# Attention values of two heads side by side on 64-column tiles, softmax sums on 32-column tiles once for two units

## The chip, the cores and the metric

The kernel runs on the 8 cores of one Trainium2 chip, as one program of which each core computes an eighth: one latent sample of 4096 tokens and four context prompts of 256 tokens. The metric is the device time in microseconds of the slowest core. The cores don't exchange data, so one core's trace shows the whole path.

## What is computed

One trunk layer: RMSNorm, an input projection, two attention mixers, a gated merge, an MLP and a final RMSNorm. The change lies in the two mixers. Mixer A is grouped-query attention over 512 context keys and 4096 latent keys, mixer B a neighbourhood attention over 8 grid rows of keys and the 512 context keys:

```python
# mixer A, per block of queries
s = jnp.einsum('bqgrd,bkgd->bgrqk', qblk, k).astype(jnp.float32) * scale
p = jax.nn.softmax(s, axis=-1).astype(v.dtype)
return jnp.einsum('bgrqk,bkgd->bqgrd', p, v)
# mixer B, per grid row: local scores with a bias, context scores, one softmax
p = jax.nn.softmax(jnp.concatenate([s_loc, s_ctx], axis=-1), axis=-1).astype(v.dtype)
o = jnp.einsum('bhqn,bnhd->bqhd', p[..., :n_loc], vr.reshape(b, n_loc, h, dh))
return o + jnp.einsum('bhqk,bkhd->bqhd', p[..., n_loc:], ctx_v)
# merge
m = jax.nn.sigmoid(ga) * (a_o @ w_br_a) + jax.nn.sigmoid(gb) * (b_o @ w_br_b)
```

Both mixers have 8 heads of 64 channels. A softmax is computed as exp, then a sum over the keys, then a division of the summed values.

## The kernel before

Four stages follow each other: projections (to about 500 us of the trace), the context prompts' attention (to about 708 us), eight rounds of latent attention with the merge woven in (to about 2576 us, and the last two merges to 2695 us), and the MLP. All instructions are written by hand, engine by engine, in function `mixers()`; nothing is reordered by a scheduler, and semaphores hold the engines together.

The work of attention is a list of **units** (`flat`). A unit is a block of 128 keys against 512 queries (256 for prompts) for one pair of heads. Units come in **passes** over the keys of one mixer and one head pair j: the first and the last unit of a pass carry the flags `first` and `last`. A latent round has four A passes of 36 dense units, together the A sweep, and four B passes of 9 units: 4 dense context units, 4 local units (each four key blocks of 128 against 128 queries, with a bias added by an identity matmul) and 1 odd unit (64 queries per block). A prompt pass has 2 units.

- TensorE, `pe`: for step n it issues `front(n)`, the scores of unit n, then the merge's pieces that the table `place` puts at n, then `back(n - 2)`, the values of unit n - 2. `front` (line 1104) multiplies 64 channels of each head on its own half of the array's rows, two matmuls side by side, into two of four score banks; so `front(n)` waits until ScalarE has done unit n - 2. `back` (line 1159, local 1165, odd 1170) multiplies with the stationary operand `[values | ones]` of head 0 and `[ones | values]` of head 1, 128 rows by 128 columns: bank 4 gathers head 0's values on partitions 0 to 63 and its sums, each 64 times, on 64 to 127, bank 5 the same for head 1 with the halves exchanged. The ones lie between the values of two heads in `LB`, `VA` and `VAp`.
- ScalarE, `act` (line 1252): one exp per unit over both heads' 1024 scores, into one of six `PT` buffers; for the even merge pieces a tanh of 512 columns behind it (line 1242).
- The merge's pieces (`piece`, lines 1206 and 1215), 40 per round: in each A pass seven places with 12, 8, 4, 8, 4, 8 and 4 matmuls of 128 rows, 128 columns and 512 moving columns (offsets 2, 8, 13, 18, 23, 28, 33), in each B pass 16 such matmuls at offset 2. They use banks 6 and 7.
- VectorE, `dve`: `finalize` at the end of each pass: four copies out of banks 4 and 5 (lines 1273 to 1276), the last of which frees the banks (`s_o`), a reciprocal of the sums (1278) and the product (1283) into `AOA` or `AOB`, which SyncE stores. For the merge pieces it also drains banks 6 and 7, after the `finalize` that stands ahead of them.
- SyncE, `sp`, loads queries, keys, values and the merge's weights, and waits on `s_pv`, the count of finished `back` units, for buffers; ScalarE waits on it as well, six units behind.

Of the kernel before, what the change touches and what calls it, by code (L numbers as in the profile page):

```python
# [6 lines left out]
F32 = mybir.dt.float32  # L7
BF16 = mybir.dt.bfloat16
AF = mybir.ActivationFunctionType
ALU = mybir.AluOpType  # L10
# [52 lines left out]
def build():  # L63
# [699 lines left out]
    def mixers():  # L763
# [24 lines left out]

        flat = [(qi,) + u for qi in range(nt) for u in units(qi)]
        N = len(flat)  # L790
        begin = [min(n for n in range(N) if flat[n][0] == qi) for qi in range(nt)] + [N]

        def pair_rows(qi, p):
# [8 lines left out]
        def odd_pairs(qi):  # L802
            return [p for p in range(4) if 2 <= 4 * (qi - 4) + p <= 29]
# [15 lines left out]
        with ExitStack() as st:  # L819
            def sb(name, shape, dt):  # L820
                return sbuf(st, name, shape, dt)

            def sm(name):
                return sem(st, name)
# [6 lines left out]
            AOB = sb("AOB", [128, 4, 512], BF16)  # L831
            oT = sb("oT", [128, 512], F32)
            rs = sb("rs", [128, 512], F32)
            hTm = sb("hTm", [128, 8, 512], BF16)
            AOm = sb("AOm", [128, 8, 512], BF16)
            MT = sb("MT", [128, 8, 512], BF16)
# [19 lines left out]
            s_qk = sm("a_scores")  # L856
            s_exp = sm("a_probs")
            s_pv = sm("a_probs_used")
            s_o = sm("a_out_copied")
            s_rc = sm("a_sums_inverted")  # L860
            s_norm = sm("a_out_normed")
            s_aoa = sm("a_outA_stored")
# [223 lines left out]
            def pe(e):  # L1086
# [53 lines left out]
                def back(n, hp):  # L1140
                    qi, m, j, what, first, last = flat[n]
                    T = seqs[qi][2]
                    e.wait_ge(s_exp, n + 1)
                    if first and hp >= 1:
                        e.wait_ge(s_o, hp)
                    if n == begin[4] + 144:
                        e.wait_ge(s_one, 1)
                        e.wait_ge(s_cv, 128)
                    for h in range(2):
                        bo = ps[4 + h]  # L1150
                        P = PT[n % NPT]
                        vs = slice(64 * h, 64 * h + 128)
                        if what[0] == "dense":
                            kt = what[1]
                            if m == "A":
                                V = (VAp if qi < 4 else VA)[:, kt, vs]
                            else:
                                V = LB[:, kt + (4 if qi < 4 else 0), j, vs]
                            mm = e.matmul(bo[:, 0:T], lhsT=V, rhs=P[:, h, 0:T], start=first, stop=last,  # L1159
                                          skip_group_check=True)  # L1160
                        elif what[0] == "local":
                            p = what[1]
                            k0 = pair_rows(qi, p)[0]
                            for b in range(4):
                                mm = e.matmul(bo[:, p * 128:(p + 1) * 128], lhsT=LB[:, ring(k0 + b), j, vs],
                                              rhs=P[:, h, b * 128:(b + 1) * 128], start=False, stop=last,
                                              skip_group_check=True)
                        else:
                            for i, p in enumerate(odd_pairs(qi)):
                                mm = e.matmul(bo[:, p * 128 + 64:(p + 1) * 128],  # L1170
                                              lhsT=LB[:, ring(pair_rows(qi, p)[0] + 4), j, vs],
                                              rhs=P[:, h, i * 64:(i + 1) * 64], start=False, stop=last,
                                              skip_group_check=True)
                    mm.then_inc(s_pv, 1)

                def piece(g, c):
                    if R.before((g, c)):
# [40 lines left out]
                    mm.then_inc(R.full, 1)  # L1218

                hp = 0  # L1220
                for n in range(N + 2):
# [8 lines left out]
                e.wait_ge(s_o, HP)  # L1230
                for g, c in tail:
                    piece(g, c)

# [22 lines left out]
                    gate(g, c)  # L1256

            def dve(e):
                e.memset(LB[:, 0:4, :, 64:128], 1.0).then_inc(s_one, 1)
# [6 lines left out]
                def finalize(n, hp):  # L1266
                    qi, m, j, what, first, last = flat[n]
                    T = seqs[qi][2]
                    b0, b1 = ps[4], ps[5]
# [429 lines left out]
```

## Time and profile before

| | us |
|---|---|
| Median of 3 runs | 3915.55 (3914.37 to 3919.11) |
| The profiled execution | 3912.55 |
| Its span on the slowest core, core 4 | 3910.6 |
| Spans of the 8 cores | 3889.9 to 3910.6 |
| TensorE busy in the span | 3442.8 |
| ScalarE busy | 2026.8 |
| VectorE busy | 1293.5 |

The span runs from a core's first instruction to its last. Busy TensorE means that some matmul is in flight; ends of matmuls are modelled, so lengths are read from the distance of starts. Times of a place are us from the start of the span. PEclk is the granted TensorE clock: 1.00 is 2.4 GHz, 0.50 is 1.2 GHz. Two matmuls of one `front` start within a few ns of each other; the timeline shows them as one row "x2".

### The profile page before, as it was taken

What the parts mean: (1) busy time and instruction counts of PE and PEld (TensorE: products, weight loads), DVE (VectorE), ACT (ScalarE), POOL (GpSimd) and SP (SyncE); (2) the same over time, 40 slices, a digit from 0 to 9 for tenths busy, and PEclk for the clock granted to TensorE, in tenths of its full rate; (3) what the DMA queues carried; (4) which work ended last, traced back from release to release, by engine and by line L of the source; (5) the groups of instructions that cost most, each with busy time, mean ns of one, the idle gap of its engine ahead of it and who ended that gap; (6) DMA issues with size and microseconds to landing.
All of it is one profiled execution on the core that took longest, in us unless ns stands there. A gap on an engine that the chain in (4) does not pass through costs nothing. (4 is left out here: it accounts for less than half of the span.)

```text
span 3910.6 us, 60926 instructions; the slowest of 8 cores (3889.9 to 3910.6 us)
## 1 busy us (share of the span) xinstructions
PE 3442.8 (88%) x20756; PEld 1649.2 (42%) x21052; DVE 1293.5 (33%) x1635; ACT 2026.8 (52%) x2805; POOL 962.8 (25%) x851
## 2 busy tenths in 40 slices
PE   2999933499999999999999999996699999999999
PEld 0444410123233232323323232343467667766765
DVE  1466656214223242422324142242123222222322
ACT  1555522477877878777787877731133223322321
POOL 2588831001010010100101010023133333333332
PEclk7999955799999999999999999998899999999999
DMA  9964389982122131212213021245411101100110
GB/s 151 225 179 152 131 123 145 162 118 87 52 90 68 44 106 41 95 55 87 71 44 106 33 95 49 77 143 166 147 41 44 39 28 44 44 33 33 60 44 22
DMA packets 152022, 339.42 MB, mean 87 GB/s; under 512 B 41464, under 2 KB 84088, under 8 KB 148400
## 3 DMA queue, kind: packets, MB, share of 16 engines
q1 hardware_dynamic: 92992, 288.71, 22.7%
q0 software_dynamic: 58736, 46.80, 10.3%
q8 instruction: 183, 3.00, 0.3%
q14 instruction: 111, 0.91, 0.1%
HBM read 290.99 MB, written 116.44 MB: 104 GB/s over the span
## 5 line engine op out<-in xcount | busy, mean ns | idle before, releaser
L1252 ACT ACTIVATE PT<-P 128x1024 bf16<-128x1024 f32 (+2 forms) x1504 | 1405.3, 1009 | 614.4 <-PE P L1104 577.8
L1159 PE MATMUL P<-PT,VA 128*128 128x512 bf16 x2240 | 680.8, 383 | 11.0 <-issue 10.1
L1483 PE MATMUL P<-h2d,W 128*128 128x256 bf16 x5120 | 565.7, 273 | 43.7 <-ACT rl L1540 36.5
L1496 PE MATMUL P<-W,UT 128*128 128x512 bf16 x2500 | 552.5, 379 | 3.2
L1540 ACT ACTIVATE rl<-P 128x512 f32<-128x512 f32 x320 | 189.2, 592 | 695.7 <-PE P L1483 636.0
L1483 PEld LDWEIGHTS P<-h2d,W 128*128 128x128 bf16 x5120 | 502.3, 98 | 108.0 <-issue 44.4
L1104 PE MATMUL P<-QA,KTA 64*128 64x512 bf16 x2304 | 451.2, 384 | 63.8 <-ACT PT L1252 62.1
L1063 POOL TENSOR_TENSOR MT<-mmA,mmB 128x512 bf16<-128x512 f32 x80 | 101.3, 1267 | 1533.3 <-DVE mmB L1294 1533.3
L1496 PEld LDWEIGHTS P<-W,UT 128*128 128x128 bf16 x2560 | 249.7, 98 | 293.3
L1104 PEld LDWEIGHTS P<-QA,KTA 64*128 64x128 bf16 x2304 | 124.4, 93 | 560.2 <-issue 558.9
L1206 PE MATMUL P<-hTm,wF 128*128 128x512 bf16 x1055 | 258.5, 384 | 32.3 <-DMA wF<-wFd 26.1
L1450 POOL TENSOR_TENSOR UT<-rl 128x512 bf16<-128x512 f32 x160 | 194.0, 1212 | 375.1 <-ACT rl L1540 375.1
L1294 DVE SCALAR_TENSOR_TENSOR mmB<-sg,P 128x512 f32<-128x512 f32 x80 | 55.0, 687 | 672.3 <-PE P L1206 672.3
L1278 DVE RECIPROCAL rs<-rs 128x512 f32<-128x512 f32 (+1 forms) x96 | 270.7, 2820 | 10.2 <-DVE oT L1276 0.5
L1581 DVE TENSOR_TENSOR UT<-rl 128x512 bf16<-128x512 f32 x160 | 144.1, 901 | 361.6 <-ACT rl L1540 296.6
L1159 PEld LDWEIGHTS P<-PT,VA 128*128 128x128 bf16 x2304 | 147.4, 97 | 270.1 <-issue 224.6
L1594 DVE TENSOR_TENSOR x<-P,G 128x512 f32<-128x512 f32 x80 | 55.3, 691 | 501.1 <-PE P L1496 501.1
L1458 POOL TENSOR_TENSOR x<-x,x1d 128x512 f32<-128x512 f32 x80 | 101.1, 1264 | 420.4 <-DVE x L1594 420.4
L1294 DVE SCALAR_TENSOR_TENSOR mmA<-sg,P 128x512 f32<-128x512 f32 x80 | 54.9, 687 | 422.1 <-PE P L1206 378.6
L1069 POOL TENSOR_TENSOR xm<-tt,xm 128x512 f32<-128x512 f32 x80 | 99.8, 1267 | 355.3 <-DVE tt L1302 342.1
L1159 PE MATMUL P<-PT,LB 128*128 128x512 bf16 (+1 forms) x320 | 96.3, 387 | 79.7 <-DVE oT L1276 79.7
L1206 PEld LDWEIGHTS P<-hTm,wF 128*128 128x128 bf16 x1088 | 96.6, 98 | 159.0 <-issue 62.7
(163 smaller groups left out, 3388.0 us busy)
## 6 DMA issues: line engine op xcount, KB each, us to landing
wF<-wFd SPq DMA_DIRECT2D x72, 768.0 KB, 4.3
X<-xm SPq DMA_DIRECT2D x40, 512.0 KB, 2.8
x1d<-X SPq DMA_DIRECT2D x20, 1024.0 KB, 4.9
p_xt<-xs SPq DMA_DIRECT2D x32, 512.0 KB, 4.0
xm<-xs SPq DMA_DIRECT2D x32, 512.0 KB, 4.3
ys<-x SPq DMA_DIRECT2D x32, 512.0 KB, 2.6
p_wm<-w_mod POOLq DMA_DIRECT2D x12, 1024.0 KB, 24.6
HT<-p_hT SPq DMA_DIRECT2D x10, 1024.0 KB, 6.0
```

The lines of the kernel that those rows point to most:

```text
L1063: e.tensor_tensor(out=MT[:, f, :], in0=mm2[0][:, :], in1=mm2[1][:, :], op=ALU.add).then_inc(s_mt, 1)
L1104: mm = e.matmul(ps[s + h][:, 0:T], lhsT=K, rhs=Q[r, j, 0:T], start=True, stop=True, skip_group_check=True)
L1159: mm = e.matmul(bo[:, 0:T], lhsT=V, rhs=P[:, h, 0:T], start=first, stop=last, skip_group_check=True)
L1206: mm = e.matmul(b[:, :], lhsT=wF[k][:, w0 + i, :], rhs=x[:, i, :], start=i == 0, stop=i == n - 1, skip_group_check=True)
L1252: e.activation(out=PT[n % NPT][:, :, 0:w], in_=P8[:, s:s + 2, 0:w], func=AF.Exp).then_inc(s_exp, 1)
L1278: e.reciprocal(out=rs[:, 0:T], in_=rs[:, 0:T]).then_inc(s_rc, 1)
L1294: e.scalar_tensor_tensor(out=mm2[k][:, :], in0=sg[G % 2][:, :], scalar=1.0, in1=b[:, :], op0=ALU.add, op1=ALU.mult).then_inc(R.out["dve"], 1)
L1450: e.tensor_tensor(out=UT[:, fp * 2:fp * 2 + 2, :], in0=rv, in1=rv, op=ALU.mult).then_inc(s_ut["pool"], 1)
L1483: mm = e.matmul(ps[b][:, e2 * 256:(e2 + 1) * 256], lhsT=W1[:, c, f * 128:(f + 1) * 128], rhs=h2T[k][:, c, :], start=c == 0, stop=c == 7, s ...
L1496: mm = e.matmul(ps[b][:, :], lhsT=UT[:, f, s * 128:(s + 1) * 128], rhs=W2[:, f, hh * 512:(hh + 1) * 512], start=f == 0, stop=f == 31, skip ...
L1540: e.activation(out=rl[fp % 2][:, :], in_=ps[R.bank(("u", i, fp))][:, :], func=AF.Relu).then_inc(R.out["act"], 1)
L1581: e.tensor_tensor(out=UT[:, fp * 2:fp * 2 + 2, :], in0=rv, in1=rv, op=ALU.mult).then_inc(s_ut["dve"], 1)
```

## The change

The values of the two heads go side by side: `back` now takes only 64 value columns as the stationary operand, for head h on column tile h of 64 (`tile_position=(0, 64 * h)`), and both heads write to bank 4, head 0 to partitions 0 to 63 and head 1 to 64 to 127. The sums are computed apart by a new function `sums(n, hp)`, called behind every second `back` of a pass (and behind its last one), for the one or two units since the last call: a tile of ones, 128 by 32, is the stationary operand on column tile t = 2h + (unit's index mod 2) of 32, and the four tiles write to four groups of 32 partitions of bank 5. For local units each head issues its four matmuls, and then the other head. `s_pv` is now counted by `sums`, by one or two units at a time, and a new `s_po` by the last `back` of a pass. In `finalize` one copy of 128 partitions takes the values out and signals `s_o`; four copies of 32 partitions take the sums with neighbouring groups exchanged into `rt`, a fifth takes them in place into `rs` and signals `s_sc`, for which the first `sums` of the next pass waits; an addition of `rs` and `rt` is new ahead of the reciprocal. The ones in `LB` are no longer filled.

```diff
@@ def back(n, hp) @@
-                        bo = ps[4 + h]
+                        r = slice(64 * h, 64 * h + 64)
+                        bo = ps[4][r, :]
-                        vs = slice(64 * h, 64 * h + 128)
+                        vs = slice(128 * h, 128 * h + 64)
+                        tp = (0, 64 * h)
...
-                                          skip_group_check=True)
-                    mm.then_inc(s_pv, 1)
+                                              skip_group_check=True, tile_position=tp)
+                    if last:
+                        mm.then_inc(s_po, 1)
+
+                def sums(n, hp):
...
+                    k = index[n] % 2
+                    if index[n] < 2 and hp >= 1:
+                        e.wait_ge(s_sc, hp)
+                    for u in range(n - k, n + 1):
+                        what = flat[u][3]
+                        for h in range(2):
+                            t = 2 * h + index[u] % 2
+                            bo = ps[5][32 * t:32 * t + 32, :]
+                            P = PT[u % NPT]
+                            tp = (0, 32 * t)
+                            if what[0] == "dense":
+                                mm = e.matmul(bo[:, 0:T], lhsT=ones[:, :], rhs=P[:, h, 0:T], start=index[u] < 2,
+                                              stop=last, skip_group_check=True, tile_position=tp)
+                            elif what[0] == "local":
+                                p = what[1]
+                                for b in range(4):
+                                    mm = e.matmul(bo[:, p * 128:(p + 1) * 128], lhsT=ones[:, :],
+                                                  rhs=P[:, h, b * 128:(b + 1) * 128], start=False, stop=last,
+                                                  skip_group_check=True, tile_position=tp)
...
+                    mm.then_inc(s_pv, k + 1)
@@ pe @@
                         back(n - 2, hp)
+                        if index[n - 2] % 2 or flat[n - 2][5]:
+                            sums(n - 2, hp)
@@ finalize @@
-                    e.wait_ge(s_pv, n + 1)
+                    e.wait_ge(s_po, hp + 1)
                     if hp >= 1:
                         e.wait_ge(s_norm, hp)
-                    e.tensor_copy(out=rs[0:64, 0:T], in_=b0[64:128, 0:T])
-                    e.tensor_copy(out=rs[64:128, 0:T], in_=b1[0:64, 0:T])
-                    e.tensor_copy(out=oT[0:64, 0:T], in_=b0[0:64, 0:T])
-                    e.tensor_copy(out=oT[64:128, 0:T], in_=b1[64:128, 0:T]).then_inc(s_o, 1)
+                    e.tensor_copy(out=oT[:, 0:T], in_=ps[4][:, 0:T]).then_inc(s_o, 1)
+                    e.wait_ge(s_pv, n + 1)
+                    for t in range(4):
+                        e.tensor_copy(out=rt[32 * t:32 * t + 32, 0:T], in_=ps[5][32 * (t ^ 1):32 * (t ^ 1) + 32, 0:T])
+                    e.tensor_copy(out=rs[:, 0:T], in_=ps[5][:, 0:T]).then_inc(s_sc, 1)
+                    e.wait_ge(s_sc, hp + 1)
+                    e.tensor_tensor(out=rs[:, 0:T], in0=rs[:, 0:T], in1=rt[:, 0:T], op=ALU.add).then_inc(s_sd, 1)
```

On TensorE's queue in an A pass, around the merge piece at offset 13 (four matmuls, `AOm`) and the units behind it. Line 1104 (now 1112) is `front`, 1159 (now 1168) `back`, 1206 (now 1246) the merge piece, 1201 the dense `sums`; the sizes are those of the written region. Before:

```order
L1104 MATMUL P<-QA,KTA 128x512 x2
L1206 MATMUL P<-AOm,wF 128x512 x4
L1159 MATMUL P<-PT,VA 128x512 x2
L1104 MATMUL P<-QA,KTA 128x512 x2
L1159 MATMUL P<-PT,VA 128x512 x2
L1104 MATMUL P<-QA,KTA 128x512 x2
L1159 MATMUL P<-PT,VA 128x512 x2
L1104 MATMUL P<-QA,KTA 128x512 x2
```

And of the changed kernel:

```order
L1201 MATMUL P<-PT,ones 32x512 x4
L1112 MATMUL P<-QA,KTA 128x512 x2
L1168 MATMUL P<-PT,VA 64x512 x2
L1112 MATMUL P<-QA,KTA 128x512 x2
L1246 MATMUL P<-AOm,wF 128x512 x4
L1168 MATMUL P<-PT,VA 64x512 x2
L1201 MATMUL P<-PT,ones 32x512 x4
L1112 MATMUL P<-QA,KTA 128x512 x2
L1168 MATMUL P<-PT,VA 64x512 x2
L1112 MATMUL P<-QA,KTA 128x512 x2
L1168 MATMUL P<-PT,VA 64x512 x2
```

One `sums` row of four matmuls now stands behind every second `back`; `front`, piece and `back` keep their places.

On the same queue in a B pass, from the third local unit's bias on: line 1116 (now 1124) is the bias of a local unit, 1122 (1130) its scores, 1128 and 1135 (1136 and 1143) the odd unit's, 1165 (1174) the local `back`, 1206 of the changed kernel the local `sums`. Before:

```order
L1116 MATMUL P<-BT,idb 128x512 x2
L1122 MATMUL P<-QB,KTB 128x128 x8
L1165 MATMUL P<-PT,LB 128x128 x8
L1116 MATMUL P<-BT,idb 128x512 x2
L1122 MATMUL P<-QB,KTB 128x128 x8
L1165 MATMUL P<-PT,LB 128x128 x8
L1128 MATMUL P<-BT,idb 128x128 x2
L1135 MATMUL P<-QB,KTB 128x64 x4
L1165 MATMUL P<-PT,LB 128x128 x8
L1104 MATMUL P<-QB,KTB 128x512 x2
```

And of the changed kernel:

```order
L1124 MATMUL P<-BT,idb 128x512 x2
L1130 MATMUL P<-QB,KTB 128x128 x8
L1174 MATMUL P<-PT,LB 64x128 x8
L1124 MATMUL P<-BT,idb 128x512 x2
L1130 MATMUL P<-QB,KTB 128x128 x8
L1174 MATMUL P<-PT,LB 64x128 x8
L1206 MATMUL P<-PT,ones 32x128 x16
L1136 MATMUL P<-BT,idb 128x128 x2
L1143 MATMUL P<-QB,KTB 128x64 x4
L1174 MATMUL P<-PT,LB 64x128 x8
L1112 MATMUL P<-QB,KTB 128x512 x2
L1174 MATMUL P<-PT,LB 64x128 x8
```

Behind each second local `back` stand 16 short matmuls with the ones.

## Rows read from the trace of the kernel before

**Rows 1.** The page: instructions and busy time by engine, and TensorE's granted clock in 40 slices.

```profile
PE 3442.8 (88%) x20756; PEld 1649.2 (42%) x21052; DVE 1293.5 (33%) x1635; ACT 2026.8 (52%) x2805; POOL 962.8 (25%) x851
...
PEclk7999955799999999999999999998899999999999
```

**Rows 2.** Stretches: length, busy PE, PEld, DVE, ACT, POOL; clock, DMA share, GB/s.

```profile
1198.60:1375.90 177.30, 167.33 (x767) 50.92 (x781) 38.19 (x40) 142.69 (x161) 9.95 (x8) 1.00 0.17 55
1375.90:1428.40 52.50, 51.30 (x470) 25.12 (x478) 32.35 (x32) 34.60 (x37) 10.16 (x9) 1.00 0.37 123
500.00:714.00 214.00, 59.99 (x265) 16.27 (x267) 123.48 (x193) 42.45 (x68) 43.50 (x58) 0.51 1.04 140
```

**Rows 3.** By tile QA in one round, by tile QB over six: first and last start.

```profile
L1104 PE MATMUL P<-QA,KTA x288: 372/386/388, 1198.6 to 1375.0; 64*128 64x512 bf16 x144
...
L898 SPq DMA_DIRECT2D QB<-QBd x6: 319/319/320, 1198.2 to 2347.0; - x6
```

**Rows 4.** Waits in one A sweep: engine, tile, line, releaser: total us, times, longest.

```profile
ACT PT L1252 <- PE P L1104: 34.4, 29, 2.5
...
PE P L1104 <- ACT PT L1252: 7.8, 17, 0.5
```

**Rows 5.** Timeline of TensorE in an A pass: start, length, then the instructions.

```profile
1504.05 0.39 PE L1104 MATMUL P<-QA,KTA 64*128 64x512 bf16 x2
1504.37 0.11 PEld L1159 LDWEIGHTS P<-PT,VA 128*128 128x128 bf16 x2 [0.23 <-issue]
1504.37 0.60 PE L1159 MATMUL P<-PT,VA 128*128 128x512 bf16 x2
...
1504.91 0.39 PE L1104 MATMUL P<-QA,KTA 64*128 64x512 bf16 x2
...
1507.23 1.90 PE L1206 MATMUL P<-hTm,wF 128*128 128x512 bf16 x8
...
1508.96 0.59 PE L1159 MATMUL P<-PT,VA 128*128 128x512 bf16 x2
...
1509.49 0.39 PE L1104 MATMUL P<-QA,KTA 64*128 64x512 bf16 x2
```

**Rows 6.** Timeline of ScalarE in the same pass.

```profile
1503.74 4.85 ACT L1252 ACTIVATE PT<-P 128x1024 bf16<-128x1024 f32 x5 [0.58 <-PE P L1104]
1510.04 1.02 ACT L1252 ACTIVATE PT<-P 128x1024 bf16<-128x1024 f32 x1 [1.45 <-PE P L1104]
1510.96 0.59 ACT L1242 ACTIVATE sg<-P 128x512 f32<-128x512 f32 x1
```

**Rows 7.** Timeline of TensorE in a B pass: dense and local units.

```profile
925.99 0.61 PE L1159 MATMUL P<-PT,LB 128*128 128x512 bf16 x2
926.43 0.59 PE L1116 MATMUL P<-BT,idb 128*128 128x512 bf16 x2
...
930.00 0.39 PE L1104 MATMUL P<-QB,KTB 64*128 64x512 bf16 x2
930.32 0.62 PE L1165 MATMUL P<-PT,LB 128*128 128x128 bf16 x8
930.88 0.39 PE L1104 MATMUL P<-QB,KTB 64*128 64x512 bf16 x2
```

**Rows 8.** Timeline of VectorE and TensorE between prompt passes.

```profile
602.41 1.75 DVE L1278 RECIPROCAL rs<-rs 128x256 f32<-128x256 f32 x1 [0.46 <-DVE oT L1276]
...
604.27 0.43 DVE L1283 TENSOR_TENSOR AOB<-oT,rs 128x256 bf16<-128x256 f32 x1
...
604.80 0.43 DVE L1273 COPY rs<-P 64x256 f32<-64x256 f32 x1
...
606.63 1.75 DVE L1278 RECIPROCAL rs<-rs 128x256 f32<-128x256 f32 x1
...
606.67 0.58 PE L1159 MATMUL P<-PT,VAp 128*128 128x256 bf16 x2 [2.79 <-DVE oT L1276]
```

**Rows 9.** Waits from the prompts to the first sweep.

```profile
PE P L1159 <- DVE oT L1276: 136.1, 29, 29.4
...
DVE AOB L1283 <- DMA AOBd<-AOB: 42.7, 2, 27.1
...
PE P L1206 <- DMA wF<-wFd: 26.1, 1, 26.1
```

**Rows 10.** Groups by line and shape in latent rounds: count, busy us, mean ns.

```profile
L1278 DVE RECIPROCAL rs<-rs 128x512 f32<-128x512 f32 x51 | 171.0, 3353 | 5.2
...
L1276 DVE COPY oT<-P 64x512 f32<-64x512 f32 x51 | 35.4, 694 | 0.7
```

More of the change, by code:

```diff
@@ L790, in mixers @@
         N = len(flat)
+        index = [0] * N
+        for n in range(1, N):
+            index[n] = 0 if flat[n][4] else index[n - 1] + 1
         begin = [min(n for n in range(N) if flat[n][0] == qi) for qi in range(nt)] + [N]
@@ L833, in mixers @@
             rs = sb("rs", [128, 512], F32)
+            rt = sb("rt", [128, 512], F32)
+            ones = sb("ones32", [128, 32], BF16)
             hTm = sb("hTm", [128, 8, 512], BF16)
@@ L858, in mixers @@
             s_pv = sm("a_probs_used")
+            s_po = sm("a_out_summed")
             s_o = sm("a_out_copied")
+            s_sc = sm("a_sums_copied")
+            s_sd = sm("a_sums_added")
             s_rc = sm("a_sums_inverted")
@@ L1172, in back @@
                                               rhs=P[:, h, i * 64:(i + 1) * 64], start=False, stop=last,
-                                              skip_group_check=True)
-                    mm.then_inc(s_pv, 1)
+                                              skip_group_check=True, tile_position=tp)
+                    if last:
+                        mm.then_inc(s_po, 1)
+                def sums(n, hp):
+                    qi, m, j, what, first, last = flat[n]
+                    T = seqs[qi][2]
+                    k = index[n] % 2
[16 more added lines that the diff above has]
+                                                  rhs=P[:, h, b * 128:(b + 1) * 128], start=False, stop=last,
+                                                  skip_group_check=True, tile_position=tp)
+                            else:
+                                for i, p in enumerate(odd_pairs(qi)):
+                                    mm = e.matmul(bo[:, p * 128 + 64:(p + 1) * 128], lhsT=ones[:, :],
+                                                  rhs=P[:, h, i * 64:(i + 1) * 64], start=False, stop=last,
+                                                  skip_group_check=True, tile_position=tp)
+                    mm.then_inc(s_pv, k + 1)
                 def piece(g, c):
@@ L1220, in pe @@
                 hp = 0
+                e.wait_ge(s_one, 1)
                 for n in range(N + 2):
@@ L1227, in pe @@
                         back(n - 2, hp)
+                        if index[n - 2] % 2 or flat[n - 2][5]:
+                            sums(n - 2, hp)
                         if flat[n - 2][5]:
                             hp += 1
-                e.wait_ge(s_o, HP)
+                e.wait_ge(s_sc, HP)
                 for g, c in tail:
@@ L1258, in dve @@
             def dve(e):
-                e.memset(LB[:, 0:4, :, 64:128], 1.0).then_inc(s_one, 1)
+                e.memset(ones[:, :], 1.0).then_inc(s_one, 1)
                 e.wait_ge(s_g1, 32)
@@ L1268, in finalize @@
                     T = seqs[qi][2]
-                    b0, b1 = ps[4], ps[5]
-                    e.wait_ge(s_pv, n + 1)
+                    e.wait_ge(s_po, hp + 1)
                     if hp >= 1:
                         e.wait_ge(s_norm, hp)
-                    e.tensor_copy(out=rs[0:64, 0:T], in_=b0[64:128, 0:T])
-                    e.tensor_copy(out=rs[64:128, 0:T], in_=b1[0:64, 0:T])
-                    e.tensor_copy(out=oT[0:64, 0:T], in_=b0[0:64, 0:T])
-                    e.tensor_copy(out=oT[64:128, 0:T], in_=b1[64:128, 0:T]).then_inc(s_o, 1)
+                    e.tensor_copy(out=oT[:, 0:T], in_=ps[4][:, 0:T]).then_inc(s_o, 1)
[5 more added lines that the diff above has]
+                    e.tensor_tensor(out=rs[:, 0:T], in0=rs[:, 0:T], in1=rt[:, 0:T], op=ALU.add).then_inc(s_sd, 1)
+                    e.wait_ge(s_sd, hp + 1)
                     e.wait_ge(s_o, hp + 1)
```

2 lines of the change are left out of this document (removed).

## The prediction

> **What bounds the kernel now.** I read the page's engine rows first: TensorE is busy for 88% of the span, ScalarE for 52% [rows 1]. Then the windows of the stages that the change touches. In an A sweep TensorE is busy for 167.3 of 177.3 us and ScalarE for 142.7; in the B part of a round TensorE is busy for 51.3 of 52.5 us and ScalarE for 34.6; in both the granted clock is 1.00, the 2.4 GHz level [rows 2]. A round takes (2347.0 - 1198.2) / 5 = 229.8 us, and there are eight [rows 3]. So B is TensorE's. A is less plain: there ScalarE stands idle for 34 us, 29 times, nearly one time for each of the 28 places of merge pieces, while TensorE waits for ScalarE 17 times, 7.8 us in all [rows 4]. The two alternate, since only two pairs of score banks lie between them: during a piece ScalarE runs dry, and between pieces it sets the pace.
>
> **The pace of each, from the timelines.** A dense step without a piece takes TensorE 1504.91 - 1504.05 = 0.86 us: 0.32 from `front` to `back`, 0.54 from there to the next `front` [rows 5]. A stream of 512 columns takes 0.216: the piece of eight needs 1508.96 - 1507.23 = 1.73 [rows 5]. The two score matmuls share the array, one stream, so 0.32 is 0.216 + 0.10, and 0.54 is two streams + 0.10. The 0.10 is a gap wherever the array goes from half rows to full rows or back. From piece to `back`, both full rows, there is none (1.73 is eight streams); nor is there from a dense `back` to the bias matmul, 926.43 - 925.99 = 0.44 for two streams [rows 7]. ScalarE takes 4.85 us for five exps, 0.97 each, and 0.59 for a tanh [rows 6]. Both are more than 0.86, apart from pieces.
>
> **A sweep: what goes and comes.** `back` falls from two streams to one where the two column tiles run side by side; the sums add one stream of four tiles per two units. Each change of how the array is cut costs one gap, if the columns' cut costs what the rows' cut does. A step without sums is then 0.32 + 0.32 = 0.64 us, one with sums 0.96, mean 0.80 against 0.86. Between pieces that is worth nothing: ScalarE needs 0.97 [rows 6], before and after. At a piece P the time goes by TensorE from one `front` to the next: before 0.32 + P + 0.53 [rows 5]. Now a gap comes between piece and `back`: 0.32 + P + 0.10 + 0.22 + 0.10, which is 0.11 less; where sums follow, 0.32 more on top, which is 0.21 more. The order shows that the pieces of 12, 8, 8 and 8 have no sums behind them and the three of 4 have. So per pass -4 x 0.11 + 3 x 0.21 = +0.2 us, four passes +0.8.
> The loads of the extra tiles: the trace has no column tile. Nearest rows: the second of two loads delays its matmul by 0.01 (0.60 for two matmuls, of which one is modelled as 0.38, so starts 0.22 apart against 0.216) [rows 5]; the two loads overlap, 0.11 for both. Lower bound 0; upper bound a whole load with nothing over it, 0.10. I take 0.01 per extra tile, since the rows show loads hidden: 144 x 0.01 + 72 x 0.03 = 3.6 us of TensorE, of which a third, near the pieces, counts: +1.2. **A sweep: +2 us.**
>
> **B part: what goes and comes.** Here each stream counts. A local `back` is eight matmuls of 128 columns, 930.88 - 930.32 = 0.56 with a gap, so 0.056 each [rows 7]. Before, a pass streams 4 x 0.43 (dense) + 4 x 8 x 0.056 + 8 x 0.05 (odd) = 3.9 us of `back`. Now the dense ones take 4 x 0.216. The local ones come head by head: four in a row on one tile, so only the fourth and the fifth can overlap, 4 x 7 x 0.056; the odd 7 x 0.05; together 2.8. Sums: 2 x 0.216 dense, two calls of 16 short matmuls of which 13 follow one another, 2 x 13 x 0.056, and 7 x 0.05 odd: 2.2. That is 5.0, +1.1 per pass. Gaps per pass: five bias matmuls now follow a column cut instead of full rows, five calls of sums, one piece ahead of `back`: 11 x 0.10 = +1.1. Loads some +0.1. Nothing covers any of this, TensorE being busy for 98% there [rows 2]. +2.3 per pass, **B part: +9 us.**
>
> A rule of the Trainium skill speaks to the gaps: by TensorEngine Tiling (Array Packing), Tiling Modes, changing the mode, not just the tile, drains TensorE. By that rule, the trace agrees where the rows are cut (0.10), and the columns' cuts would cost the like; without it the sum is that of the first rival below.
>
> **Prompts.** VectorE paces them: from one reciprocal to the next 606.63 - 602.41 = 4.22 us, and TensorE's values wait for its last copy [rows 8]. The copies cost by columns, not partitions: 0.43 for 64 partitions, as the product's 0.43 for 128 [rows 8]. Six copies replace four and an addition and a semaphore step come in: 2 x 0.43 + 0.43 + 0.1 = +1.4 per pass, at most 32 x 1.4 = 44 us. Values wait for one copy instead of four now, but that frees nothing while VectorE is the pace. What covers it: 42.7 us of waiting for a store of AOB and 26.1 us of waiting for the merge's weights at the first sweep [rows 9], with the DMA engines fully taken (share 1.04 [rows 2]) by transfers that don't depend on VectorE. I take +5, bounds -5 and +44.
>
> **VectorE in rounds.** A `finalize` costs 4 x 0.69 + 3.35 + 0.69 = 6.8 us before [rows 10] (the product priced as a copy), and 8.9 with three more operations. A B pass lasts 13.1 us, an A pass 44, and the two merge drains add 1.4: it fits. The new wait of the first `sums` on `s_sc` (five copies behind the last `sums`, 3.5 us) is covered in rounds by `front`, the piece of 12 or 16 matmuls (2.6 or 3.5 us) and two `back`s. `s_pv` now comes up to a unit later; ScalarE is six units away.
>
> **Sum.** 8 x (2 + 9) + 5 = +93 us on the profiled execution's 3912.55: 4006. The median of the runs shown lies 3.0 above that execution: 4009, I say **4010 us**.
>
> **The rivals.**
> *No gap between cuts with full rows* (piece, bias, values and sums follow freely): for it speaks that full rows follow full rows without one in every row I have [rows 5, 7]; against it, that all of those have the same columns. Pieces without sums then gain 0.22, those with sums come out even: -0.9 per pass, and with loads A is -3 us; B is 4 x (1.1 + 0.1) = +5. 8 x 2 + 5 = +21: 3937. Chance 0.15.
> *The loads of column tiles don't hide.* The nearest row for a load is 0.11 for two [rows 5]. At 0.10 for each extra one, dense steps average 0.32 + 0.42 + 0.62 / 2 = 1.05, above ScalarE's 0.97; a sweep is then 144 x 1.05 + 192 streams of pieces (41.5) + 28 gaps = 195, +18. In B the 68 short matmuls that follow one another cost 0.10 instead of 0.056 (+3.0 per pass), dense ones +1.0, with the 2.3: +25 per part. 8 x 43 + 5 = +349: 4265. Half the price of the loads gives 4135; tiles that don't run side by side at all (each unit then 0.22 for the second value stream and 0.32 for the sums' other three) give some +550. Chance 0.17 for over 4085.
> The Trainium skill, TensorEngine Tiling (Array Packing), Restrictions, says that column tiling turns off Fast Weight Load; the Trainium skill, TensorE: Matmul & The Clock Gate, LDWEIGHTS, gives a load as its columns divided by 1.2 GHz, so 53 ns for 64 and 27 for 32, an estimate by those pages that no row here shows: 144 x 0.05 + 72 x 0.08 = 13 us of TensorE per sweep, a third of it counting, and 1 in B, would give 4040.
> *Faster than before*: no gap between full-row cuts, and short matmuls of different tiles do overlap though they are issued head by head. From that point a local `back` takes 4 x 0.056 and 16 short sums the same 8 x 0.056 per call at most half: B streams 3.0 instead of 3.9, -0.9 per pass, -28 in all, A -24, prompts +5: 3865. Against it: starts in the trace keep program order. Chance 0.11; it decides from where B's +1.1 per pass of streams turns negative.
> *A lower clock*, from a TensorE that does less at a time: the prompts, busy for 60 of 214 us, stand at 0.51, and the A sweep, busy for 94%, at 1.00 [rows 2]. After the change it would be busy for some 90%; I give it under 0.03, within the slow tail.
>
> **How the numbers follow.** Forecast (gaps as at the rows' cut, loads mostly hidden, 3960 to 4085) 0.55; no gap 0.15, of it 0.02 faster, 0.04 the same; faster rival 0.11; slow tail 0.19. A measurement of this kernel can tell 0.2%, some 8 us, from no change. Faster 0.13, same 0.05, slower 0.82. The range leaves out the faster rival and the far end of the tail: 3910 to 4140.
>
> **What the new profile would show.** Starts from `back` to the next `front`: 0.32 for values alone, 0.64 with sums; 0.22 would mean no gap, 0.4 and more that loads show. B parts of 61 us against 52.5, A sweeps of 179 against 177, still 28 or so spells in which ScalarE runs dry. Two value matmuls with starts within 0.01 to 0.02; if they are 0.2 apart, the tiles don't overlap and all is off. Prompt reciprocals 5.6 apart, and a shorter wait for the merge's weights. The forecast is wrong if the short matmuls of sums run side by side, if the clock row leaves 1.00 in the rounds, or if the delay of the prompts reaches the first sweep whole.

## The result: slower by 1.3%, and the profile after

The changed kernel takes 3965 us where the kernel before takes 3914 to 3919: a ratio of 1.0128, 95% interval 1.0110 to 1.0145. The median of its four timed executions, 4140.7 us, says little, since in two of them all four cores of one die showed a lower granted clock; all whole times here are from executions without that (a single one where a run below has one time and no interval), and traces are read on core 4. The forecast was 4010 us with a range of 3910 to 4140: the direction and the range hold, the size does not quite, +53 us on the profiled executions (3965.23 against 3912.55) where +93 was forecast. And the three parts of the sum came out very unlike each other.

First the page after, which answers to [rows 1]: busy time by engine, and the clock in slices.

```profile
PE 3446.9 (87%) x24684; PEld 1686.5 (43%) x24988; DVE 1460.5 (37%) x1923; ACT 2031.0 (51%) x2805; POOL 963.4 (24%) x851
...
PEclk6999955799999999999999999998799999999999
```

TensorE issues 3928 more matmuls and is busy for 4 us more. VectorE is busy for 167 us more. The clock row is the old one to a digit or two.

The windows that answer to [rows 2]: an A sweep, a B part, the prompts; length, then busy PE, PEld, DVE, ACT, POOL, clock, DMA share, GB/s.

```profile
1459.90:1639.10 179.20, 166.10 (x1076) 56.06 (x1088) 46.12 (x52) 142.87 (x161) 11.17 (x9) 1.00 0.17 55
1639.10:1693.10 54.00, 52.61 (x640) 23.91 (x648) 40.27 (x44) 34.70 (x37) 8.96 (x8) 1.00 0.34 119
500.00:731.00 231.00, 58.99 (x385) 20.53 (x383) 154.87 (x273) 39.98 (x66) 43.58 (x58) 0.51 1.04 138
```

An A sweep is 1.8 us longer, a B part 1.5, and the first sweep starts at 731.0 instead of 708.4. By tile, as in [rows 3]: the last line's first and last start, over five, give the round.

```profile
L1112 PEld LDWEIGHTS P<-QA,KTA x2304: 92/92/102, 731.0 to 2569.9; 64*128 64x128 bf16 x192
...
L906 SPq DMA_DIRECT2D QB<-QBd x6: 319/320/320, 1226.8 to 2391.7; - x6
```

(2391.7 - 1226.8) / 5 = 233.0 us against 229.8. So the 53 us are: 22.6 by the start of the first sweep, some 25 from there to the last merge (eight rounds with 3.2 each), and 5 in the unchanged MLP stage. Of the 22.6, 3.6 were there before the first prompt score (511.0 against 507.4), where nothing is changed. What is left for the prompts is 19 on core 4. Over the eight cores the prompts, from their first score to the first score of a sweep, took 193.5 to 203.1 us before and take 217.1 to 224.9 now, 21 more on the mean. The 5 of the last stage are no more than the cores differ by: from the last score of an A pass to the end it is 1378.7 to 1388.2 us over the eight cores before and 1379.3 to 1393.4 after.

The waits of one A sweep, which answer to [rows 4], hardly moved: ScalarE still runs dry 28 times.

```profile
ACT PT L1295 <- PE P L1112: 36.2, 28, 2.3
PE P L1112 <- ACT PT L1295: 9.5, 40, 0.3
...
PE P L1201 <- DVE rs L1319: 0.9, 4, 0.3
```

TensorE's timeline in an A pass, against [rows 5]:

```profile
1469.48 0.41 PE L1168 MATMUL P<-PT,VA 128*64 128x512 bf16 x2
1469.81 0.40 PE L1201 MATMUL P<-PT,ones 128*32 128x512 bf16 x4
1470.14 0.39 PE L1112 MATMUL P<-QA,KTA 64*128 64x512 bf16 x2
1470.47 1.90 PE L1246 MATMUL P<-hTm,wF 128*128 128x512 bf16 x7
1472.30 0.41 PE L1168 MATMUL P<-PT,VA 128*64 128x512 bf16 x2
1472.64 0.39 PE L1112 MATMUL P<-QA,KTA 64*128 64x512 bf16 x2
```

The number with the star is the cut of the array, rows by columns of one tile: 64\*128 for scores, 128\*64 for values, 128\*32 for sums, 128\*128 for pieces and biases.

Both value matmuls are in flight for 0.41 together, and the next row starts 0.33 or 0.34 after them: one stream of 0.216 and a gap of 0.12. Four sums take one stream and 0.12 too (0.33 from 1469.81 on). From the piece of eight (one record is missing) to the values it is 1.83 instead of 1.73: the gap ahead of the column cut. All three were forecast at 0.32 and 0.10.

TensorE's timeline in a B pass, against [rows 7]:

```profile
1649.75 0.42 PE L1174 MATMUL P<-PT,LB 128*64 128x128 bf16 x8
1650.10 0.60 PE L1124 MATMUL P<-BT,idb 128*128 128x512 bf16 x2
...
1650.97 0.42 PE L1174 MATMUL P<-PT,LB 128*64 128x128 bf16 x8
1651.32 0.44 PE L1206 MATMUL P<-PT,ones 128*32 128x128 bf16 x16
1651.69 0.39 PE L1136 MATMUL P<-BT,idb 128*128 128x256 bf16 x2
```

Here is the first surprise: eight local value matmuls take 0.35 with their gap, so 0.24 of streams, where 0.45 stood before and 0.39 was forecast; sixteen short sums take 0.37, so 0.25 of streams, where 13 x 0.056 = 0.73 was forecast. So the matmuls of different column tiles seem to run side by side though they are issued tile by tile; an experiment below tests this.

VectorE between prompt passes, against [rows 8]:

```profile
598.50 1.75 DVE L1324 RECIPROCAL rs<-rs 128x256 f32<-128x256 f32 x1 [0.17 <-DVE rs L1321]
...
600.89 0.42 DVE L1315 COPY oT<-P 128x256 f32<-128x256 f32 x1
601.35 1.72 DVE L1318 COPY rt<-P 32x256 f32<-32x256 f32 x4
603.08 0.42 DVE L1319 COPY rs<-P 128x256 f32<-128x256 f32 x1
603.61 0.43 DVE L1321 TENSOR_TENSOR rs<-rs,rt 128x256 f32<-128x256 f32 x1
604.21 1.75 DVE L1324 RECIPROCAL rs<-rs 128x256 f32<-128x256 f32 x1 [0.17 <-DVE rs L1321]
```

5.71 us from one reciprocal to the next, 4.22 before; the four copies of 32 partitions cost 0.43 each, as much as one of 128.

### The profile page after: what moved, and what is told of

Same layout as the page of the kernel before. It is cut to its first block and busy times, and to the rows that moved or that the text cites. A ratio compares the mean times of both kernels' runs of the same rounds, so it can differ in the third digit from the quotient of the medians.

```text
span 3963.3 us, 69461 instructions; the slowest of 8 cores (3936.3 to 3963.3 us)
## 1 busy us (share of the span) xinstructions
PE 3446.9 (87%) x24684; PEld 1686.5 (43%) x24988; DVE 1460.5 (37%) x1923; ACT 2031.0 (51%) x2805; POOL 963.4 (24%) x851
## 3 DMA queue, kind: packets, MB, share of 16 engines
q0 software_dynamic: 58736, 46.80, 10.3%
## 5 line engine op out<-in xcount | busy, mean ns | idle before, releaser
L1168 PE MATMUL P<-PT,VA 128*64 128x512 bf16 x2304 | 468.1, 403 | 0.0
L1201 PE MATMUL P<-PT,ones 128*32 128x512 bf16 (+1 forms) x2688 | 268.5, 389 | 40.0 <-DVE rs L1319 39.9
L1246 PE MATMUL P<-hTm,wF 128*128 128x512 bf16 x958 | 239.2, 385 | 47.1 <-DMA wF<-wFd 25.2
L1168 PEld LDWEIGHTS P<-PT,VA 128*64 128x64 bf16 x2304 | 125.9, 106 | 305.0 <-issue 305.0
L1318 DVE COPY rt<-P 32x512 f32<-32x512 f32 (+1 forms) x384 | 229.8, 598 | 6.9
```

The lines of the kernel that those rows point to most:

```text
L1201: mm = e.matmul(bo[:, 0:T], lhsT=ones[:, :], rhs=P[:, h, 0:T], start=index[u] < 2, stop=last, skip_group_check=True, tile_position=tp)
L1246: mm = e.matmul(b[:, :], lhsT=wF[k][:, w0 + i, :], rhs=x[:, i, :], start=i == 0, stop=i == n - 1, skip_group_check=True)
L1318: e.tensor_copy(out=rt[32 * t:32 * t + 32, 0:T], in_=ps[5][32 * (t ^ 1):32 * (t ^ 1) + 32, 0:T])
```

## The experiments

Times of these runs are compared with the kernel before on the same chips, 3907 to 3931 us, and with the changed kernel's 3965. What is told first is the prompts, then the columns' cuts, then the pace of the sweeps, then what the findings give together.

### The prompts put back

```diff
@@ back @@
+                        if whole(qi, m):
+                            bo, vs, tp = ps[4 + h], slice(64 * h, 64 * h + 128), None
...
@@ finalize @@
+                    if whole(qi, m):
+                        e.tensor_copy(out=rs[0:64, 0:T], in_=b0[64:128, 0:T])
+                        e.tensor_copy(out=rs[64:128, 0:T], in_=b1[0:64, 0:T])
+                        e.tensor_copy(out=oT[0:64, 0:T], in_=b0[0:64, 0:T]).then_inc(s_sc, 1)
+                        e.tensor_copy(out=oT[64:128, 0:T], in_=b1[64:128, 0:T]).then_inc(s_o, 1)
...
```

Here `whole` holds for the prompts; their `sums` are left out, and `finalize` is otherwise the changed kernel's.

> The changed kernel with the 32 prompt passes put back to whole 128-column operands and four copies; the latent rounds stay changed. Theory (the prompts' part of the loss is VectorE's longer finalize, 5.70 us per pass against 4.22): passes 4.2 apart again, the first sweep starts some 19 to 22 us earlier, 3943 to 3948 us. Rival (the loss up to the first sweep comes from elsewhere, or the waits for DMA hide it): 3958 us or more.

3937.7 us in the profiled execution, 3937.7 to 3948.2 in five; ratio to the kernel before 1.0062 (1.0038 to 1.0086), with unchanged rounds of (2357.9 - 1193.0) / 5 = 233.0. VectorE's timeline of this kernel, in the prompts, and the first and last loads of prompt and latent keys by tile QA:

```profile
558.70 1.75 DVE L1342 RECIPROCAL rs<-rs 128x256 f32<-128x256 f32 x1
562.93 1.75 DVE L1342 RECIPROCAL rs<-rs 128x256 f32<-128x256 f32 x1
```

```profile
L1116 PEld LDWEIGHTS P<-QA,KTAp x64: 98/102/115, 502.5 to 654.9; 64*128 64x128 bf16 x64
```

```profile
L1116 PEld LDWEIGHTS P<-QA,KTA x2304: 92/92/102, 698.9 to 2536.1; 64*128 64x128 bf16 x192
```

The passes are 4.23 apart again, and the prompts take 698.9 - 502.5 = 196 us, against 731.0 - 511.0 = 220 in the changed kernel and 201 before. Over the eight cores they take 196.4 to 202.8, as before. This edit puts back TensorE's operands along with `finalize`; that it is `finalize` shows in the experiment with the sums on the values' cut, where values and sums stay on column tiles but `finalize` is short, and the prompts' loss is gone too. So VectorE's longer `finalize` is the cause of the 19 us. In gross it is 32 x 1.5 = 48; the waits for the stores of AOA and AOB took up 20 of them, 22.5 us instead of 42.7 [rows 9]. Of the remaining 28, 4 fall away at the end, as the first score of a sweep now stands 10.3 us ahead of the last prompt reciprocal (731.0 and 741.3) instead of 6.0 (708.4 and 714.4); the other 5 are small terms at the start and between the passes. The waits:

```profile
DVE AOB L1329 <- DMA AOBd<-AOB: 17.1, 1, 17.1
...
DVE AOA L1329 <- DMA AOAd<-AOA: 5.4, 1, 5.4
```

These two are waits of the changed kernel, from the prompts to the first sweep. With the short `finalize` put back the wait is back as well:

```profile
DVE AOB L1347 <- DMA AOBd<-AOB: 40.6, 2, 25.7
```

The profiled execution lies 5 us under the expectation, the median of the five, 3942.7, at its lower end. On core 4 the prompts began 8.5 us earlier in this run (502.5 against 511.0); that start differs by 12 to 19 us between the cores of one execution.

### The place of the merge weights in SyncE's queue

The other half of my cover for the prompts was that the first sweep's wait for the merge weights would shrink as the prompts grew. It did not: 26.1 us before, 25.2 after. The edit, on the changed kernel:

```diff
@@ sp @@
-                    if r == 10:
+                    if r == (60 if g == 0 else 10):
                         for c in ((0, 1) if g == 0 else (g + 1,) if g < 7 else ()):
                             load_ring(c)
```

> The changed kernel with the loads of the first two ring parts moved on SyncE's queue from step 10 of the first latent round to step 60, behind the next merge weights. Theory (the 25 us for which TensorE waits for the merge weights in the first sweep are a place in SyncE's queue, behind these loads): the wait shrinks to 5 us or less, 3942 to 3950 us. Rival (the DMA engines are full with the casts of the MLP weights, and the merge weights land no earlier): wait still 20 us or more, 3960 us or more.

3940.9 us, 24 less than the changed kernel. SyncE's queue in the kernel before (start, time for the issues, tile):

```profile
716.72 0.53 SPq L908 DMA_DIRECT2D AOBd<-AOB  x1
...
718.25 6.43 SPq L915 DMA_DIRECT2D LB<-LBd  x1
...
725.43 15.42 SPq L915 DMA_DIRECT2D LB<-LBd  x1
740.94 12.73 SPq L936 DMA_DIRECT2D wF<-wFd  x2
```

and the wait that is left in the experiment:

```profile
PE P L1246 <- DMA wF<-wFd: 0.7, 1, 0.7
```

The whole chain hangs on the store of the last prompt pass (716.72): the ring loads behind it, whose issue alone takes 22 us while the DMA engines are full (busy share 1.02 from 716 to 755 us), and only then the weights. In the changed kernel the same chain begins at 743.70 and its weights are issued at 766.18: it moved with the prompts as one piece, so it covers nothing. That the engines were full was true and not what held the weights back: with the order changed they come in time. The rival falls.

### Sums on the same cut as the values

```diff
-            ones = sb("ones32", [128, 32], BF16)
+            ones = sb("ones64", [128, 64], BF16)
@@ sums @@
-                    k = index[n] % 2
+                    k = 0
-                            t = 2 * h + index[u] % 2
-                            bo = ps[5][32 * t:32 * t + 32, :]
+                            bo = ps[5][64 * h:64 * h + 64, :]
-                            tp = (0, 32 * t)
+                            tp = (0, 64 * h)
@@ pe @@
-                        if index[n - 2] % 2 or flat[n - 2][5]:
-                            sums(n - 2, hp)
+                        sums(n - 2, hp)
...
@@ finalize @@
-                    for t in range(4):
-                        e.tensor_copy(out=rt[32 * t:32 * t + 32, 0:T], in_=ps[5][32 * (t ^ 1):32 * (t ^ 1) + 32, 0:T])
-                    e.tensor_tensor(out=rs[:, 0:T], in0=rs[:, 0:T], in1=rt[:, 0:T], op=ALU.add).then_inc(s_sd, 1)
```

> The changed kernel with the sums on the same column tiles of 64 as the values, once for each unit, so without the exchange of groups and the addition in finalize. Theory (a gap of 0.11 us comes only where the cut of the array changes): sums start 0.22 behind the values, a dense step is 0.32 + 0.22 + 0.32 = 0.86; A sweeps of about 180 us, B parts of about 55, prompt passes 3.4 apart, in all about 3950 us. Rival (each new group of tiles costs a gap, whatever the cut): sums start 0.33 behind the values, steps of 0.97, A sweeps of 190 or more, 4040 us or more.

TensorE in an A pass of this kernel, from a piece of four on:

```profile
1481.72 1.03 PE L1245 MATMUL P<-AOm,wF 128*128 128x512 bf16 x4
1482.67 0.41 PE L1168 MATMUL P<-PT,VA 128*64 128x512 bf16 x2
1482.91 0.38 PE L1200 MATMUL P<-PT,ones 128*64 128x512 bf16 x2
1483.23 0.39 PE L1112 MATMUL P<-QA,KTA 64*128 64x512 bf16 x2
```

Values to sums is 0.24, sums to scores 0.32, piece to values 0.95 for 0.86 of streams. Where the cut stays, 0.02 is left; where it changes, 0.10. That is the gap's rule, told apart from "each new group of tiles". A round takes (2330.5 - 1151.6) / 5 = 235.8 us, expected 235. By the Trainium skill, TensorEngine Tiling (Array Packing), Tiling Modes, it is the change of mode and not of tile that drains TensorE; this run agrees, 0.10 against 0.02.

The time was not 3950 but 3908.9, ratio 0.9987 (0.9964 to 1.0009): the same as before. The rounds are as expected and the prompts are where I had not carried the 3.3 us per pass through (reciprocals at 560.38 and 563.69). By tile QA, the first and last loads of prompt and of latent keys:

```profile
L1112 PEld LDWEIGHTS P<-QA,KTAp x64: 98/102/113, 508.0 to 638.8; 64*128 64x128 bf16 x64
```

```profile
L1112 PEld LDWEIGHTS P<-QA,KTA x2304: 92/93/102, 659.5 to 2510.0; 64*128 64x128 bf16 x192
```

From 508.0 to 659.5 the prompts take 151.5 us: 50 less than before, of which 32 x 0.9 = 29 is VectorE's. Some 15 of the other 20 are in the waits for DMA (18 us for stores instead of 42.7, with 10 more for loads of QA); why they shrink as well was not tested.

### Short sums on two tiles instead of four

```diff
@@ sums @@
-                            t = 2 * h + index[u] % 2
+                            t = 2 * h + (index[u] % 2 if what[0] == "dense" else 0)
```

> The changed kernel with the short sums of local and odd units on two column tiles instead of four, so 16 short matmuls share two tiles. Theory (short matmuls of different tiles run side by side though they are issued tile by tile, so the time is that of one tile's share): 0.25 us of streams per call become 0.47, B parts of 55.6 to 56 us against 54.0. Rival (they run one behind the other whatever the tile): 54.0, no change.

No whole time is given for this run. Core 4 stood at a clock of 1.00 from 1000 to 2500 us, and its B pass reads:

```profile
1202.12 0.64 PE L1206 MATMUL P<-PT,ones 128*32 128x128 bf16 x16
1202.69 0.39 PE L1136 MATMUL P<-BT,idb 128*128 128x256 bf16 x2
```

0.57 against 0.37, so 0.45 of streams (eight matmuls of one tile, 8 x 0.056) against 0.25 (four of one). The round is (2404.1 - 1231.2) / 5 = 234.6 us, 1.6 more than in the changed kernel, with B parts of 55.4 us against 54.0, a little under the 55.6 to 56 expected. The time of these short matmuls is that of the fullest tile; the order of issue did not serialize them.

### An A sweep without most sums

In the latent A passes, 16 of 18 calls of `sums` are left out, and with them most of the softmax's denominator.

```diff
+                def bare(n):
+                    return flat[n][0] >= 4 and flat[n][1] == "A" and 2 <= index[n] < 34
@@ back @@
+                    elif bare(n) and index[n] % 2:
+                        mm.then_inc(s_pv, 2)
@@ pe @@
-                        if index[n - 2] % 2 or flat[n - 2][5]:
+                        if (index[n - 2] % 2 or flat[n - 2][5]) and not bare(n - 2):
```

> The changed kernel without 16 of the 18 calls of sums in each latent A pass, so its softmax sums lack most keys there. Theory (between merge pieces ScalarE sets the pace, and only what stands behind a piece counts): 3 calls of 0.33 us per pass count, and little else; A sweeps of 174 to 175 us against 179, in all 3925 to 3935 us. Rival (TensorE sets the pace of the sweep): 64 calls x 0.33 = 21 us per sweep, 3800 us.

3926.4 us. One sweep, in the view of windows and of waits:

```profile
1442.80:1617.30 174.50, 147.93 (x836) 49.86 (x833) 46.12 (x52) 142.90 (x161) 10.88 (x9) 1.00 0.17 56
```

```profile
ACT PT L1300 <- PE P L1112: 29.8, 27, 2.3
PE P L1112 <- ACT PT L1300: 25.2, 78, 0.7
```

Of 21 us of TensorE's work only 4.7 come back; the rest turns into waiting for ScalarE, 25.2 us instead of 9.5. Steps stand 0.92 apart there:

```profile
1452.06 0.39 PE L1112 MATMUL P<-QA,KTA 64*128 64x512 bf16 x2 [0.19 <-ACT PT L1300]
...
1452.98 0.39 PE L1112 MATMUL P<-QA,KTA 64*128 64x512 bf16 x2 [0.19 <-ACT PT L1300]
```

So between pieces ScalarE is the pace, and making a step of TensorE cheaper cannot pay there. This is why the change, whose aim is TensorE's time, has nothing to win in a sweep. In a B part, where every stream counts, it saves 0.9 us of streams per pass and adds gaps of 1.2.

### The change in the A passes alone

The same switch as in the first experiment, for `qi < 4 or m == "B"`, with the ones in `LB` filled again.

> The change in the latent A passes alone; prompts and B passes on whole operands again. Theory (the parts add up: A +1.8 us a sweep, B +1.5 a part, the rest by the prompts): A sweeps 179, B parts 52.5, first sweep at about 700 us, so 3912 to 3928 us, within some 0.3% of the kernel before. Rival (B's loss hangs on A's layout, or the parts don't add): B parts still 54, 3937 us or more.

3928.0 us against 3910.1 for the kernel before beside it, rounds of (2345.8 - 1186.2) / 5 = 231.9. That is the upper end of what the theory gave: A sweeps of 178.7 to 179.2 us from the second round on, as in the changed kernel, and B parts of 53.0, still 0.5 more than before although their operands are whole again. The trace shows why. Whole operands fill the sums' bank too, so in this build the first values of a B part wait for `s_sc`, VectorE's copy of the A pass's sums:

```profile
1367.51 3.63 PE L1265 MATMUL P<-wOUT,MT 128*128 128x512 bf16 x16
1371.47 0.59 PE L1176 MATMUL P<-PT,LB 128*128 128x512 bf16 x2 [0.33 <-DVE rs L1341]
```

The piece's 16 streams of 0.216 end 3.46 after its start, the values start 3.96 after it: 0.5. Without that wait a B part would be back at the 52.5 of before, so A's change costs its 1.8 and B's its 1.5, each by itself, and the two make the 233.0 of the changed kernel.

### Halving the lumps of eight

If ScalarE runs dry behind each lump, smaller lumps should help, and more so where a step of TensorE is cheap.

```diff
+        parts = {}
+        for n0, keys in sorted(place.items()):
+            n1 = n0
+            for g, c in keys:
+                if c < 32 and c % 2 == 0:
+                    parts.setdefault(n1, []).append((g, c, 0, 4))
+                    parts.setdefault(n1 + 1, []).append((g, c, 4, 8))
+                    n1 += 2
+                else:
+                    parts.setdefault(n1, []).append((g, c))
@@ pe @@
-                    for g, c in place.get(n, ()):
-                        piece(g, c)
+                    for p in parts.get(n, ()):
+                        piece(*p)
```

`piece` takes the range of its matmuls as well, and counts as done only behind its second half.

> The changed kernel with each merge piece of eight matmuls in the A sweeps issued as two halves of four in consecutive steps. Theory (a sweep is long because ScalarE runs dry behind each lump of eight, not because TensorE or ScalarE has too much work: TensorE needs 36 x 0.80 + 10.4 + gaps = 41 us of a pass of 44.7, ScalarE 37): ScalarE's dry spells shorten, A sweeps of 165 to 171 us against 179, in all 3885 to 3905 us. Rival (the sum of TensorE's work sets the sweep): 178 us or more, 3960 us.

3943.0 and 3943.4 us, ratio 1.0082 (1.0053 to 1.0112): a gain of 22 us on the changed kernel, where 60 to 80 was expected. A second run of the same kernel has the trace.

> The changed kernel with the merge's lumps of eight halved, looked at once more for its trace. By the one undisturbed time of 3943 us, 22 below the changed kernel, a sweep should take 176 us. Theory (what is left is TensorE's own work: 36 steps, the pieces and a gap at each of 11 places): ScalarE's waits in a sweep are down from some 35 us, and TensorE rests hardly at all. Rival (the head of a pass waits for VectorE's copies out of the sums' bank): waits of TensorE for VectorE's copy of the sums, 1 us or more per pass.

3941.6 us. Waits in one sweep of 177.5 us:

```profile
ACT PT L1306 <- PE P L1122: 31.4, 48, 1.5
...
PE P L1122 <- ACT PT L1306: 4.3, 23, 0.2
PE P L1211 <- DVE rs L1330: 3.9, 4, 1.1
```

ScalarE's dry spells become shorter and more (48 instead of 28) and hardly fewer us. TensorE waits less for ScalarE, 4.3 us instead of 9.5, but a pass now has 12 steps with a piece instead of seven, and each brings a gap ahead of the values (20 x 0.10 = 2.0 us a sweep), and at the head of a pass the first sums now wait for VectorE's copy, 1.0 us a pass, as the piece that covered it is cut in two. Both accounts had something: my figure of 41 us of TensorE's work per pass was too low. The steps come to 0.83, not 0.80 (gaps of 0.12 behind a column cut), and the sum is then 36 x 0.83 + 10.4 + 12 x 0.10 = 41.5, plus 2.1 of waits, against 44.4 measured; 0.8 us a pass I can't place. A round is (2375.4 - 1217.7) / 5 = 231.5 us against 233.0, which makes 12 us of the 22; the other 10 lie outside these rounds, and I can't say what they are.

> The kernel before with the same halving. Theory: ScalarE's dry spells shorten here too, but a step takes TensorE 0.86 instead of 0.80 on the mean, and the piece that covered the four copies at the head of a pass is halved, so that TensorE waits for them some 1 us per pass: A sweeps of 170 to 173 us against 177, 3865 to 3885 us, so the changed kernel's sweep is then the shorter one by 2 to 5 us. Rival (the halving gains nothing or the copies' wait takes it all): 177 us or more, 3912 us.

3903.7 us, ratio 0.9975 (0.9963 to 0.9987): a small gain, less than expected. Rounds are (2326.2 - 1183.4) / 5 = 228.6 us against 229.8. Its waits in a sweep:

```profile
ACT PT L1263 <- PE P L1114: 29.7, 48, 2.5
...
PE P L1169 <- DVE oT L1287: 6.9, 4, 1.8
```

Here the wait at the head of a pass is 1.7 us for the fourth copy, against 1.0 in the changed kernel. There the change's early release of the value bank is worth something, and it is not enough: the expectation that the changed kernel's sweep would now be the shorter one failed. From the second round on its sweeps take 177.4 to 177.8 us, those of this run 175.0 to 178.4, 176.3 on the mean; the one shown, of 175.3, is among the short ones, and why they differ is open.

### A version that beats both

Latent rounds stay as in the kernel before; only the prompts take column tiles of 64 for values and for sums, with two copies in `finalize`, and the first ring loads come at step 60.

> Latent rounds as in the kernel before; only the prompt passes on column tiles of 64 with two copies in finalize, and the first ring loads at step 60. Theory (the two gains are of different parts and add up: some 49 us by the shorter finalize of the prompts, some 25 by the queue order): A sweeps 177, B parts 52.5, 3835 to 3855 us. Rival (both shift the same wait for DMA): 3865 to 3880 us.

3857.6 us in the profiled execution, 3849.6 to 3857.6 in four; ratio to the kernel before 0.9848 (0.9825 to 0.9870). The prompts take 659.6 - 508.2 = 151 us as in the experiment with the sums on 64 columns, and the wait for the merge weights is down:

```profile
PE P L1255 <- DMA wF<-wFd: 3.6, 1, 3.6
```

Two gains of different places, 50 and 23 us. On core 4 of this execution they add, 3834.8 us against 3910.6, but that is its best: in the other three it took 3835.7 to 3849.0. The slowest core is another one here, at 3855.7, and the kernel's time falls by some 60 (medians 3852.4 against 3912.0), not by 73. The rival, 3865 to 3880 us, falls; what holds back the missing 13 is open. With the halved pieces on top:

> Latent rounds as in the kernel before with the halved merge pieces, prompts on column tiles of 64 with two copies, the first ring loads at step 60. Theory (halving is worth 10 to 14 us as on the kernel before, and adds to the other two): 3836 to 3846 us. Rival (halving fits no longer since the first sweep starts earlier): 3852 us or more.

3841.7 to 3845.0 us in three executions, ratio 0.9826 (0.9806 to 0.9846); the halving adds some 8 us more by the ratios, about what it gave alone, though the two intervals overlap.

## Why the prediction was right or wrong, step by step

- *A sweep +2 us*: right, +1.8. Its reasons hold too: gaps of 0.10 to 0.12 at each change of cut, one stream for two values and for four sums, and ScalarE as the pace between pieces (the sweep without sums).
- *Loads mostly hidden, 0.01 per extra tile*: right in kind. Within one cut, 0.02 is left between values and sums. The rival in which loads show in full fell: nothing like 0.10 per tile appears. A step is 0.83 instead of 0.80, no more, so the estimate of 53 ns per load was too high for what reaches the path. The Trainium skill, TensorEngine Tiling (Array Packing), Restrictions, has fast weight load off in column tiling; the load records of 128x64 do last 106 to 110 ns here against 97 or 98 for 128x128, though those of 128x32 last only 92 to 96.
- *B part +9 us*: wrong, +1.5. The step that failed is "four in a row on one tile, so only the fourth and the fifth can overlap, 4 x 7 x 0.056" and the 13 of 16 for the sums. Measured: 0.24 and 0.25. With these, streams per pass are 0.86 + 4 x 0.24 + 0.14 + 0.43 + 2 x 0.25 + 0.12 = 3.0, not 5.0, which is -0.9 instead of +1.1, and the eleven gaps bring +1.2: +0.3 per pass, +1.3 per part, near the 1.5 measured. The rival "faster than before" had this half right; its other half, no gap between full-row cuts, was wrong, and both would have been needed. The prediction had named this sign itself: "wrong if the short matmuls of sums run side by side". They do.
- *Prompts +5 us, bounds -5 and +44*: the bounds hold, the choice was wrong: +19. The price per pass was right (+1.4 forecast, 5.71 - 4.22 = 1.5 measured). The step that failed is "what covers it": the waits for stores did take up 20 us, but the 26 us of waiting for the merge weights took up none. They were an order in a queue that moved along, not a point in time that stood still. The shorter wait for the weights that the new profile was to show did not come (25.2 against 26.1).
- *VectorE in rounds fits*: right, with one small miss. The first sums of a pass do wait for its copies, 0.2 us a pass (0.9 in four).
- *No gap between full-row cuts*, and *a lower clock*: both fell, by 0.34, 0.33 and 1.83 in the rows above and by a clock of 1.00 in the rounds.

So +16, +74 and +5 were forecast and +14, +12 and +19 measured, with some 4 ahead of the prompts and 5 in the MLP stage, both of unchanged code. That 3965 lies in the range is no proof of the sum: B's term was 62 us too high and the prompts' 14 too low, and the range was 230 us wide. The direction rests on what was right, the gap at every change of cut and ScalarE's pace between pieces.

## What to carry to other kernels

Before making a step of the busiest engine cheaper, look which engine paces the stretch between its lumps: here TensorE was busy for 93% of a sweep of the changed kernel, and taking 21 us of its work away bought 4.7. Count the array's changes of cut, not only the streams. And before calling a DMA wait a cover, read the issuing queue: a load that stands behind a store of the stage you lengthen is lengthened with it, and moving it can be worth more than the change.

## What the runs showed of the hardware that I had not expected

- Short matmuls of different column tiles run side by side even if issued tile by tile: 16 matmuls of 128 columns on four tiles took 0.25 us, on two tiles 0.45.
- A change of the array's cut costs 0.10 to 0.12 us, with the rows full on both sides too (pieces to values 1.83 for 1.73); a new group of tiles in the same cut 0.02.
- The issue of one load of LB on SyncE's queue took 15.4 us with the DMA engines full (share 1.02), and everything behind it in the queue waited.
